# Own tokens in two halves after attention, a ring of 16, and a first key group begun in plain fp32

**Trace summary.** One profiled execution on the slowest core, in us unless ns is written; L12 is line 12 of the kernel. 1 busy time (PEld: TensorE's weight loads), 2 busy tenths in 40 slices (PEclk: granted clock), 3 DMA queues, 4 the chain that ended last, 5 costly groups with the idle time before them and its releaser, 6 DMA issues.

```text
span 385.9 us, 4073 instructions; the slowest of 8 cores (379.8 to 385.9 us)
## 1 busy us (share of the span) xinstructions
PE 287.4 (74%) x1406; PEld 133.2 (35%) x1406; DVE 229.0 (59%) x590; ACT 108.8 (28%) x237; POOL 77.9 (20%) x85
## 2 busy tenths in 40 slices
PE   5898999999999999888646438347556666666655
PEld 4677784744656785254301001001000000001000
DVE  0598887776821211139797987888555555555443
ACT  3651756467851223033331030031000000000000
POOL 1001000000000000007728235244433232331000
PEclk9699999999999999999959566665755555555555
DMA  7999899799999903965999999999999999999992
GB/s 143 298 345 323 270 336 301 213 313 331 345 336 341 348 16 85 309 225 173 293 332 345 343 346 344 345 341 345 310 321 345 347 345 335 343 345 346 323 319 109
DMA packets 19161, 114.53 MB, mean 297 GB/s; under 512 B 2629, under 2 KB 3653, under 8 KB 6597
## 3 DMA queue, kind: packets, MB, share of 16 engines
q0 software_dynamic: 9360, 67.11, 51.2%
q1 hardware_dynamic: 9781, 47.16, 37.9%
HBM read 114.00 MB, written 0.26 MB: 296 GB/s over the span
## 4 chain that ended last, share of the span: by engine, by line
DMA 42%; PE 40%; DVE 10%; ACT 3%; issue 3%; SPq 1%; POOL 1%; DVEq 0%; POOLq 0%; ACTq 0%
DMA ring<-uv,idx 39%; PE PS L492 13%; PE PS L738 5%; PE PS L601 5%; PE PS L433 3%; PE PS L434 3%; PE PS L435 3%; DMA xT<-x_t 3%; PE PS L600 2%; PE PS L630 1%; PE PS L618 1%; PE PS L483 1%; DVE sq L1104 1%; PE PS L544 1%; DVE dot_junk L1325 1%
## 5 line engine op out<-in xcount | busy, mean ns | idle before, releaser
L738 PE MATMUL PS<-ring,diag 128*64 128x512 f32 x256 | 112.0, 987 | 80.5 <-DVE diag L1314 80.5
L1388 POOL DMA_INDIRECT ring<-uv,idx x63 | 71.0, 1127 | 233.6 <-DVE idx L1251 137.3
L1325 DVE CUSTOM_DVE_ANT_0 dot_junk<-ring,h2dup 128x1024 f32<-128x1024 f32 x64 | 78.3, 1223 | 47.7 <-DMA ring<-uv,idx 47.6
L738 PEld LDWEIGHTS PS<-ring,diag 128*64 128x64 f32 x256 | 18.0, 193 | 173.1 <-DVE diag L1314 171.4
L970 ACT ACTIVATE act<-dots 128x1 f32<-128x1 f32 x64 | 13.0, 203 | 164.1 <-DVE dots L1325 164.1
L1314 DVE TENSOR_SCALAR diag<-stack,act,gate 128x64 f32<-128x64 f32 x64 | 26.0, 406 | 18.0 <-ACT act L970 17.8
L433 PE MATMUL PS<-w_hi,h_hi 128*128 128x512 f32 x64 | 26.7, 418 | 5.7 <-DVE chunk_lo L1041 5.6
L434 PE MATMUL PS<-w_hi,h_lo 128*128 128x512 f32 x64 | 26.0, 406 | 0.0
L435 PE MATMUL PS<-chunk_lo,h_hi 128*128 128x512 f32 x64 | 25.9, 405 | 0.0
L492 PE MATMUL PS<-chunk,hTo 128*64 128x512 f32 x80 | 22.3, 601 | 0.0
L601 PE MATMUL PS<-PT,xin 128*128 128x384 f32 (+1 forms) x64 | 20.7, 446 | 0.0
(11 more groups left out here) (234 smaller groups left out, 388.0 us busy)
## 6 DMA issues: line engine op xcount, KB each, us to landing
chunk<-w_in SPq DMA_DIRECT2D x12, 1024.0 KB, 15.6
pq_chunk<-w_pq SPq DMA_DIRECT2D x8, 1024.0 KB, 17.7
w_value<-w_in SPq DMA_DIRECT2D x4, 1024.0 KB, 14.2
late_chunk<-w_in SPq DMA_DIRECT2D x2, 1024.0 KB, 14.1
xin<-x SPq DMA_DIRECT2D x4, 512.0 KB, 18.4
w_branch<-w_bf SPq DMA_DIRECT2D x2, 1024.0 KB, 21.7
w_branch<-w_bd SPq DMA_DIRECT2D x2, 1024.0 KB, 22.2
late_chunk<-w_out SPq DMA_DIRECT2D x2, 1024.0 KB, 27.9
```

The lines of the kernel that those rows point to most:

```text
L738: ins = mm(PS[h * OWN:(h + 1) * OWN, 5 * W:6 * W], diag[:, j % 4, :], ring[j % RING][:, D + h * W:D + (h + 1) * W], start=(j == 0), stop=( ...
L1325: nc.vector.tensor_tensor_reduce(out=dot_junk, in0=ring[j % RING][:, 0:D], in1=h2dup, scale=1.0, scalar=0.0, op0=ALU.mult, op1=ALU.add, ac ...
L1388: nc.gpsimd.indirect_dma_start(ring[j % RING], None, uv, bass.IndirectOffsetOnAxis(ap=idx[:, j:j + 1], axis=0)).then_inc(gathered[j % RING ...
```

**Timings so far.**

| what | value |
|---|---|
| time, median of 3 runs | 407.16 us (389.22 to 407.45) |
| time of the profiled execution | 387.68 us |
| span of the profiled execution, slowest core (core 6) | 385.9 us |
| spans of the eight cores | 379.8 to 385.9 us |
| busy, share of the span | PE 74%, DVE 59%, ACT 28%, POOL 20% |
| DMA traffic of core 6 | 114.53 MB, of which 67.11 MB in the indirect DMA |
| chain that ended last, by engine | DMA 42%, PE 40%, DVE 10%, ACT 3%, issue 3% |
| largest items of that chain | DMA ring<-uv,idx 39%, PE L492 13%, PE L738 5%, PE L601 5% |

**Reference program.**

```python
def _token_mixer(h, ...):
    proj = h @ w_in
    ...                                   # differential attention -> y_a, forgetting attention -> y_b
    merged = g_a * (y_a @ w_branch_diff) + g_b * (y_b @ w_branch_fox)
    return merged @ w_out

def _peer(h, w_q, subkeys, u, v):
    ...
        q = (xb @ w_q).reshape(BLK, PEER_HEADS, 2, PEER_HALF)
        s = jnp.einsum("nhcd,hckd->nhck", q, subkeys).astype(jnp.float32)
        s1, i1 = lax.top_k(s[:, :, 0], PEER_TOPK)
        s2, i2 = lax.top_k(s[:, :, 1], PEER_TOPK)
        ...                               # top 16 of the 16 x 16 sums: expert eidx, weight gate
        ue = jnp.take(u, eidx, axis=0)
        act = jax.nn.gelu(jnp.einsum("nd,ned->ne", xb, ue), approximate=False)
        ve = jnp.take(v, eidx, axis=0)
        w = gate.astype(xb.dtype) * act
        return jnp.einsum("ne,ned->nd", w, ve)

hstream = hstream + mix
hstream = hstream + _peer(_rmsnorm(hstream, norm_ffn_g), ...)
```

**Modification.**

- From the branches on, the 64 own tokens go in two halves of 32. PSUM holds a half as 4 x 32 rows of 256 columns (`four`) where it held 2 x 64 rows of 512 (`two`). A pack of the expert query is now four heads for 32 tokens, and a gathered slot serves four heads of one half; there are still 64 slots of 1 MB.
- The gates are laid out in the same way, and the row scale of the norm is turned for it (`rows`).
- The two halves are interleaved in the lists of the engines. The second half's second branch product is split in two and placed inside the first half's chain. The sum of the first half is formed in the middle of the slots.
- The ring has 16 buffers in another order, and the first slots wait for other products.
- In the first key group, k tiles 0 and 1 are multiplied in plain fp32 from a scaled copy of x (`h_raw`), for four token tiles and k tiles 0 to 5 as the pieces come; k tiles 6 and 7 follow tile by tile. The split of k tiles 0 and 1 moves behind the other pieces.
- The sum of the squares for the norm moves from VectorE to GpSimd.

```diff
-RING = 12
+RING = 16
...
+        h_raw = over("h_raw", "V", 0, [RAW, SEQ])
...
-        ring_at = [("chunks", c * KD * W + i * 2 * D) for c in range(3) for i in range(2)] + \
-                  [("ring", r + i * 2 * D) for r in (R2, R0, R1) for i in range(2)]
+        ring_at = [(place, at0 + i * 2 * D) for place, at0 in (("chunks", 0), ("chunks", KD * W), ("ring", R2), ("chunks", 2 * KD * W), ("chunks", 3 * KD * W),
+                                                               ("kT", 0), ("ring", R0), ("ring", R1)) for i in range(2)]
...
-                 ("kv", (0, 0)), ("norms", 0), ("kv", (0, 3)), ("headT", 0), ("logits", 0), ("kv", (0, 4)), ("headT", 1), ("kv", (1, 4)), ("headT", 2),
+                 ("kv_first", 0), ("norms", 0), ("kv", (0, 0)), ("kv", (0, 1)), ("kv", (0, 2)), ("kv", (0, 3)), ("logits", 0), ("headT", 0), ("kv", (0, 4)), ("headT", 1), ("meta_row", 0), ("kv", (1, 4)), ("headT", 2),
...
-                 ("keys_mix", 7), ("value_diff", 0), ("value_fox", 0), ("ydT", 0), ("value_fox", 1), ("branch", 0), ("branch", 1), ("merge", 0),
-                 ("out", 0), ("h2", 0), ("pq", 0), ("pqT", 0), ("keys", 0), ("pq", 1), ("pqT", 1), ("h2dup", 0), ("keys", 1), ("pq", 2), ("pqT", 2),
-                 ("pq", 3), ("keys", 2), ("pqT", 3), ("keys", 3)],
+                 ("keys_mix", 7), ("value_diff", 0), ("value_fox", 0), ("ydT", 0), ("value_fox", 1), ("branch", (0, 0)), ("branch", (0, 1)), ("branch", (1, 0)), ("merge", 0),
+                 ("out", 0), ("half_branch", 0), ("h2", 0), ("half_branch", 1), ("sums", 0), ("pq", 0), ("merge", 1), ("pqT", 0), ("keys", 0), ("h2dup", 0),
+                 ("out", 1), ("h2", 1), ("sums", 1), ("pq", 1), ("pqT", 1), ("keys", 1), ("pq", 2), ("pqT", 2), ("keys", 2), ("pq", 3), ("pqT", 3), ("keys", 3),
+                 ("h2dup", 1)],
...
+        BRANCH_BANK, OUT_BANK, H2T_BANK, DUP_BANK, Y_BANK = ((2, 3), (0, 7)), (5, 7), (3, 4), ((1, 3), (0, 1)), (2, 6)
+        PQ_BANK, PQT_BANK = (1, 0), (6, 4)
...
+                if k < RAW and slot == 0:
+                    return mm(o, h_raw[:, k, i * P:(i + 1) * P], chunk[slot][:, k, :], start=(k == 0), stop=False)
                 hi, lo = w_hi[slot][:, k, :], chunk_lo[slot][:, k, :]
                 t = slice(i * P, (i + 1) * P)
                 mm(o, h_hi[:, k, t], hi, start=(k == 0), stop=False)
                 mm(o, h_lo[:, k, t], hi, start=False, stop=False)
                 return mm(o, h_hi[:, k, t], lo, start=False, stop=(k == KD - 1))
 
+            def kv_first(_):
+
+                for k in range(PIECES[-1][0]):
+                    if k < RAW:
+                        pe.wait_ge(s["x_raw"], PIECE_OF[k] + 1)
+                        pe.wait_ge(first_in[PIECE_OF[k]], 16)
+                    else:
+                        pe.wait_ge(s["h_split"], PIECE_OF[k] + 1 - RAW)
+                        pe.wait_ge(s["first_split"], PIECE_OF[k] + 1 - RAW)
+                    for t in range(NT):
+                        parts(bank(t), t, k, 0)
+
             def kv(a):
 
                 g, i = a
                 n = HEAD_OF[a]
-                if n == 0:
-                    for k in range(KD):
-                        pe.wait_ge(s["h_split"], PIECE_OF[k] + 1)
-                        pe.wait_ge(s["first_split"], PIECE_OF[k] + 1)
-                        for t in range(FIRST_TILES):
-                            ins = parts(bank(t), t, k, 0)
-                    ins.then_inc(s["kv_item"], FIRST_TILES)
+                if n < NT:
+                    pe.wait_ge(s["h_split"], len(PIECES) - RAW)
+                    pe.wait_ge(s["first_split"], len(PIECES) - RAW)
+                    for k in range(PIECES[-1][0], KD):
+                        ins = parts(bank(n), n, k, 0)
+                    ins.then_inc(s["kv_item"], 1)
...
+            def four(o, lhs, rhs, ks=range(KD), wait=None, start=True, stop=True):
+
+                for k in ks:
+                    if wait is not None:
+                        wait(k)
+                    for q in range(4):
+                        ins = mm(o[q * HOWN:(q + 1) * HOWN, :], lhs(k), rhs(q, k), start=(start and k == ks[0]), stop=(stop and k == ks[-1]))
+                return ins
...
-            def branch(n):
-                pe.wait_ge(s[("yT_ready", "yf_ready")[n]], 1)
-                pe.wait_ge(branch_in[n], 16 + 16 * 2)
-                two(bank(2 + n), lambda k: yT[:, n, k, :], lambda h, k: w_branch[n][:, k, h * W:(h + 1) * W], range(4)).then_inc(s["branch_done"], 1)
...
+            def branch_part(t, n, ks):
+                if t == 0:
+                    pe.wait_ge(s[("yT_ready", "yf_ready")[n]], 1)
+                    pe.wait_ge(branch_in[n], 16 + 16 * 2)
+                return four(bank(BRANCH_BANK[t][n])[:, 0:QUARTER], lambda k: yT[:, n, k, TOKENS[t]], lambda q, k: w_branch[n][:, k, q * QUARTER:(q + 1) * QUARTER],
+                            ks, None, ks[0] == 0, ks[-1] == 3)
+
+            def branch(a):
+                branch_part(*a, range(4)).then_inc(s["branch_done"], 1)
+
+            def half_branch(part):
+                ins = branch_part(1, 1, range(2 * part, 2 * part + 2))
+                if part:
+                    ins.then_inc(s["branch_done"], 1)
+
+            def turn(b, src, signal):
+
+                for j in range(2):
+                    ins = nc.tensor.transpose(PS[:, b * W + j * P:b * W + (j + 1) * P], src[:, j * P:(j + 1) * P], ident[:, :])
+                ins.then_inc(s[signal], 1)
+
+            def merge(t):
+                pe.wait_ge(s["merged_ready"], t + 1)
+                if t:
+                    pe.wait_ge(s["mT_ready"], 1)
+                turn(4, merged[:, COLS[t]], "mT_psum")
+
+            def out_(t):
+                pe.wait_ge(s["mT_ready"], t + 1)
+                four(bank(OUT_BANK[t])[:, 0:QUARTER], lambda k: mT[:, t, k % 2, k // 2, :], quarter(out_chunk), range(KD), wait_pair("O")).then_inc(s["out_done"], 1)
...
             def pq_(m):
 
-                p, hl = divmod(m, 2)
-                c = slice(hl * 2 * P, (hl + 1) * 2 * P)
+                t, p = divmod(m, 2)
+                pe.wait_ge(s["h2T_ready"], t + 1)
                 if m == 0:
-                    pe.wait_ge(s["mix_early"], KD)
-                elif m == 1:
                     pe.wait_ge(s["yf_ready"], 1)
-                else:
+                if m == 2:
                     pe.wait_ge(s["dup_ready"], 1)
+                if m >= 2:
                     pe.wait_ge(s["pqs_ready"], m - 1)
-                for part in range(2):
-                    ins = two(PS[:, (m % 2) * W:(m % 2) * W + 2 * P], lambda k: h2T[:, k % 4, k // 4, :],
-                              lambda h, k: pq_chunk[2 * p + h][:, k, c], TURNED[part * KD // 2:(part + 1) * KD // 2],
-                              wait_turned("h2T_ready", wait_pair(f"PQ{p}")), part == 0, part == 1)
-                    if (m, part) == (0, 0):
-                        h2_sums()
-                ins.then_inc(s["pq_done"], 1)
+                four(bank(PQ_BANK[p])[:, 0:2 * P], lambda k: h2T[:, t, k % 2, k // 2, :], quarter(pq_chunk[2 * p:2 * p + 2]), range(KD),
+                     wait_pair(f"PQ{p}")).then_inc(s["pq_done"], 1)
...
-            def h2dup_(_):
-
-                pe.wait_ge(s["pqs_ready"], 2)
-                pe.wait_ge(s["h2_ready"], 1)
-                for h in range(2):
-                    ins = mm(bank(h), dup[:, h, :], h2, start=True, stop=True)
+            def h2dup_(t):
+
+                pe.wait_ge(s["h2_ready"], t + 1)
+                pe.wait_ge(s["pqs_ready"], (1, PACKS)[t])
+                for q in range(4):
+                    o = bank(DUP_BANK[t][q // 2])[:, COLS[q % 2]]
+                    for r in range(4):
+                        ins = mm(o[r * HOWN:(r + 1) * HOWN, :], ident[:, q * HOWN:(q + 1) * HOWN], h2[:, COLS[t]], start=True, stop=True)
                 ins.then_inc(s["dup_psum"], 1)
...
-                    ins = mm(PS[h * OWN:(h + 1) * OWN, 5 * W:6 * W], diag[:, j % 4, :],
-                             ring[j % RING][:, D + h * W:D + (h + 1) * W], start=(j == 0), stop=(j == SLOTS - 1))
+                t = j // (2 * TOPK)
+                for q in range(4):
+                    ins = mm(bank(Y_BANK[t])[q * HOWN:(q + 1) * HOWN, 0:QUARTER], diag[:, j % 4, :],
+                             ring[j % RING][:, D + q * QUARTER:D + (q + 1) * QUARTER], start=(j % (2 * TOPK) == 0), stop=(j % (2 * TOPK) == 2 * TOPK - 1))
                 ins.then_inc(s["y_done"], 1)
...
+            def xraw(j):
                 if j == 0:
                     act.wait_ge(small_in, 16)
                 act.wait_ge(xT_in[j], 16)
                 for k in range(*PIECES[j]):
-                    ins = nc.scalar.activation(h_hi[:, k, :], xT[:, k, :], ACT.Copy, scale=small[:, S_MIXG + k:S_MIXG + k + 1])
-                ins.then_inc(s["x_high"], 1)
+                    ins = nc.scalar.activation(h_raw[:, k, :], xT[:, k, :], ACT.Copy, scale=small[:, S_MIXG + k:S_MIXG + k + 1])
```

(102 more changed lines are left out.)

211 lines of the change are left out of this document (104 added, 107 removed).

**Estimate beforehand.** Once expert rows flow, DMA was taken to bound the kernel, so an earlier first gather shortens it almost one for one. Gains of 6, 1, 1.4 and 1 us made about 9.4 us: 380 us expected, range 373 to 397 us.

**After the run.** Change in run time: +4.2%.

The change made the kernel slower. The median of 4 runs is 405.11 us (403.67 to 405.75) against 398.19 us (387.76 to 407.45) before, ratio 1.0423 with a 95% interval of 1.0364 to 1.0482. The ratio rests on the runs of before at 388 and 389 us; its two at 407 us are left out, since later runs of this kernel that took 405 and 409 us had a part of the cores at a lower clock. The profiled execution took 404.81 us, its span is 402.9 us (core 2), and the eight cores lie between 397.5 and 402.9 us.

What follows compares the result with a forecast made beforehand.

Steps and rivals of the forecast that it cites:

- the lower level of before: Starting point of the forecast: runs of before lie at 389 and 407 us, and 380 us was expected from the lower.
- that of the start: At the start TensorE waits until 10.63 us for the split; plain fp32 starts sooner but costs more per product: 1 us net.
- the 2.5 us said: At the start: how much sooner plain fp32 was to let TensorE begin than waiting for the split until 10.63 us.
- 6 + 1 + 1.4 = 8.4 us: Gains claimed for an earlier first gather (6), queues ramping up (1) and the last slots with the final sum (1.4).
- 6 said: Before the first gather: halved branch and output products, less about 1 us for inserted branch pieces, bring it 6 us earlier.
- 1.4 us said: At the end: the last slot alone needs half its time and the final sum is half as wide, saving 1.4 us.
- the 1 us for the filling of the queues: While queues ramp up: the larger ring and slots that wait for fewer products may give 1 us more.
- The forecast's way to no gain: Second half's query packs finish late behind more VectorE work, buffers 8 to 15 come free late, queues run dry: 388 us.

Runs made afterwards that it cites:

- the new start alone: Kernel before with only the new first key group (plain fp32, four token tiles, squares on GpSimd): 394.91 and 413.15 us on one chip, 411.07 us on another.
- the halves alone: Changed kernel with the first key group of before put back: 383.57 to 384.23 us with no core at low clock, ratio 0.9822.

**Why the prediction was wrong.**

The forecast was 380 us, 9.4 us less than the lower level of before; measured were 405 us. The step that failed is that of the start: "plain fp32 starts about 2.5 us sooner but costs more in each product: 1 us net". It costed the products with the clock taken as given, and did not ask what they do to the clock.

**The main cause.** The plain fp32 products of the first two k tiles bring the granted clock of TensorE from 1.00 to 0.81, in most executions and on most cores, and it stays there until about 175 us, through a stretch in which TensorE sets the time. With these two k tiles split into high and low parts like the others, and nothing else altered but where that split stands in the lists of ScalarE and VectorE, the kernel took 383.74 us and none of 32 cores was at low clock; as changed, on the same chip, it took 403.07 us with 36 of 40 at low clock (a mean near 0.69): 19.3 us. The trace of the changed kernel shows the products on core 2 from 7.02 us on without a pause at clock 1.00, and on all eight cores the clock falls to 0.81 between 10 and 12 us. In one execution of the changed kernel two cores were spared; they kept a mean clock of 0.75 and needed 379 and 381 us, while the other six at 0.69 to 0.70 needed 396 to 401 us. At full clock, then, plain fp32 for two k tiles neither gains nor loses as much as can be seen; the forecast gave it 1 us. The products do not bring the clock down every time: with the new start alone one execution had all eight cores at 1.00 through attention, and took 394.91 us. The size of the loss agrees with the clock: from the sum of squares' matmuls to the end of attention it is 117.3 us before (30.95 to 148.3) and 135.1 us after (34.74 to 169.8), 1.15 times as long, where matmuls that are bound by the clock alone take up to 1/0.81 = 1.23 times as long (1.97 us for 1.61 us in a group of six of 128x384).

The Trainium skill, page "TensorE: Matmul & The Clock Gate", section "Seeing it yourself", tells of such a level: a peak-current limit that takes TensorE to 13/16 (81.2%) of the full clock, and that depends on the data. The traces agree with the level, 0.81. They differ on two points, and there the measurement decides: the page lets the limit take a whole die of four cores, while here single pairs were low and the pair beside them was not; and the page advises to reckon with that level for all-core dense matmul, while the kernel before ran at 1.00 from 16 us to 180 us on all eight cores. What in the plain fp32 products brings it on (a higher power, which was not measured, or that with them TensorE works early at full clock without a pause) was only argued, and no run separates the two. That TensorE begins at full pace is not needed: without the small matmuls that warm it up, its first products ran at half pace for 3 to 6 us, and 26 of 32 cores still went low.

**The rest of the start.** The forecast took the move of the squares to GpSimd for nothing. The changed kernel with plain fp32 taken out is 0.8% behind the halves alone (ratios 0.9906 and 0.9822 to before, on different chips; 386.2 against 383.6 to 384.2 us on one chip), 2 to 3 us. In it the values of the forgetting attention are copied at 149.2 us, with the halves alone at 147.1 us (means of eight cores, on one chip), so most of this lies ahead of the end of attention. The traces of the changed kernel with the additions on GpSimd and on VectorE show one part of it: VectorE's split of x, 748 ns each when it adds the squares itself, takes 1508 ns beside the additions on GpSimd, and an addition takes 1467 ns there for 689 ns on VectorE. TensorE then waits 4.93 us for the split where it waits 3.41 us with the additions on VectorE; behind either wait its clock is at 0.50 for 3 to 5 us. What the additions and the fourth token tile each cost in time was not separated: with the additions back on VectorE the changed kernel took 403.42 and 402.81 us, on a chip on which the changed kernel itself was not run. The Trainium skill, page "SBUF — State Buffer", section "SBUF: two separate sides", says that VectorE with two SBUF inputs and a GpSimd instruction that reads SBUF take the same pair of ports, each for the whole instruction; the split has two such inputs, and the doubled time agrees.

**The start itself.** TensorE began real work 3.6 us sooner (7.02 for 10.63 us), more than the 2.5 us said, but the matmuls of the squares came 3.8 us later (34.74 for 30.95 us), since the splits behind were late and the matmuls from 20 us on ran at 0.50 and 0.81. Starting sooner brought nothing.

**What was right.** The halves after attention do what was said of them. With the old start put back and the halves kept, the kernel took 383.6 to 384.2 us against 389.9 to 391.5 us, 7.0 us less (ratio 0.9822), where the sum for this part was 6 + 1 + 1.4 = 8.4 us. From the copy of the values of the forgetting attention to the first gather it is 20.2 us instead of 26.3 us: 6.1 us, for 6 said. The output product of a half takes 3.5 us (176.92 to 180.40 us), half of 7.1 us, so four groups of 32 rows do run side by side. From the start of the last dot product to the end of the last sum it is 3.4 us instead of 4.6 us: 1.2 us, for 1.4 us said. The missing term is the 1 us for the filling of the queues. From the first gather to the last dot product it takes, as the mean of eight cores on one chip, 206.9 us with the halves alone and 205.8 us with the new start alone, which keeps the old part behind attention; on another chip it is 205.3 us in the changed kernel and 204.2 us with the new start alone. So the larger ring and the halves lose 1 us there, where a gain of 1 us was said. From 200 to 360 us the queues of core 5 are at 0.98 to 1.00 with the halves alone and at 0.99 before, so they are full in both; why the stretch is longer was not tried.

**The risk that was named.** The forecast's way to no gain was that buffers 8 to 15 come free late and the queues run dry. With the halves alone GpSimd did wait 11.67 us for the query product before slot 8 (issued at 192.57 us), but the queues were at 0.94 to 1.04 in every window from 176 to 196 us: eight slots in flight bridged it. The loss came from a place for which no risk was named.

The ledger, from runs on two chips: halves -7.0 us, four tiles and squares on GpSimd about +3, plain fp32 and its clock +19.3, together about +15; measured on the chip of the 19.3 us are 403.07 - 387.20 = +15.9 us.

**What to carry to other kernels.**

A matmul costs its own time and what it does to the clock of those behind it. When a kernel on all cores changes what TensorE does at full clock, read the granted clock of each core in the stretches behind, before any engine's waits, and try the change's parts one at a time. Hold the clock row against the duration of instructions that did not change, since at the start of one run it read 1.00 while they took twice as long. Here one part brought 7 us, and another of two k tiles cost 19 us mostly in a stretch that this part does not touch. Work moved to an idle GpSimd is not free where VectorE reads two tiles of SBUF at the same time: each split took 1508 ns for 748 ns.

**What the runs showed of the hardware.**

- A third level of TensorE's clock, 0.81, between half and full. It came 4 to 5.5 us after the first plain fp32 product, and 8 to 11 us after it with the 11 small matmuls that warm TensorE up taken out. A pause of 5 us and a stretch at 0.50 did not end it: the clock went back to 0.81 and not to 1.00. It ended between 170 and 177 us, in the branch and output products; on core 2 of the changed kernel it was back at 1.00 about 1 us before TensorE paused (0.47 us at 176.4 us), and a pause of 0.69 us at 125 us had not brought it back.
- It comes to pairs of cores (0 and 1, 2 and 3, 4 and 5, 6 and 7) and not to a whole die: in one execution cores 0 and 1 had a mean clock of 0.69, and 2 and 3 of the same die 0.75. A low mean clock is seen without plain fp32 too, on 16 of 280 cores, and how easily it comes differs from chip to chip: the new start alone had 4 of 16 cores low on one chip and 32 of 32 on another.
- The clock row can read 1.00 before TensorE has that pace. Without the warming matmuls it is 1.00 on core 0 from 4 us on, but the weight loads of the first products from 6.73 to 10.3 us take 0.34 us and start every 0.85 us, for 0.19 us and 0.43 us right behind: the pace of the half clock. On the eight cores full pace begins between 8 and 12 us.
